# Two-block transformer kernel: pairs of further expert turns moved one place later in the expert loop

### What does this kernel compute?

```python
D_MODEL, SEQ, DEPTH = 1024, 256, 2
N_EXPERTS, TOP_K, EXPERT_FF = 64, 8, 256

def moe_ffn(h, router_w, router_bias, w_gate, w_up, w_down, ws_gate, ws_up, ws_down):
    ...
    _, eidx = lax.top_k(jnp.where(emask, sel, -jnp.inf), TOP_K)
    ...
    def run_block(args):
        e, toks, ws = args
        xb = x_pad[toks]
        hb = jax.nn.silu(xb @ w_gate[e]) * (xb @ w_up[e])
        return (hb @ w_down[e]) * ws[:, None]
    ...
    return (routed + shared).reshape(B, S, D)

def first_block(x, c, ...):
    for l in range(DEPTH):
        ...
        y = token_mixer(h, ...)
        x = layer_norm(ALPHA * x + gate1 * y, ln1_g[l], ln1_b[l])
        h = x * (1 + scale2) + shift2
        y = moe_ffn(h, ...)
        x = layer_norm(ALPHA * x + gate2 * y, ln2_g[l], ln2_b[l])
    return x
```

### Which lines change?

The places of the further pairs move from 2, 5, 8, ..., 47 to 3, 6, 9, ..., 45 and 47. There are still 16 of them, and the fixed experts keep their order.

```diff
         def spills(b):
-            return b % 3 == 2
+            return b % 3 == 0 and b > 0 or b == PAIRS - 1
```

### Where does the old version spend its time?

The page is one execution under the profiler, slowest core; times in us unless marked ns, Lnnn a source line. Parts: engine busy times, 40 slices in busy tenths (PEclk is TensorE's granted clock), DMA queues, the critical chain, the costliest instruction groups (busy, mean ns, idle before and its releaser), DMA issues.

```text
span 3916.0 us, 44919 instructions
## 1 busy us (share of the span) xinstructions
PE 3444.2 (88%) x18567; PEld 2349.7 (60%) x18567; DVE 1592.3 (41%) x2727; ACT 779.3 (20%) x1138; POOL 600.0 (15%) x556
## 2 busy tenths in 40 slices
PE   7888999997878899999399968787989996878799
PEld 3755333432566334333298658775989865878498
DVE  2434233324434333232553265543545425654354
ACT  1211111110130111111232222111333313211132
POOL 4401333331630233333100000000000000000000
PEclk9888999998978899999699988898999997989899
DMA  7545999997744899999653310013555431000452
GB/s 276 211 187 229 392 386 390 381 382 267 273 170 171 340 385 384 380 381 370 217 195 128 124 43 1 22 45 117 194 177 182 142 104 63 1 22 10 152 178 92
DMA packets 305397, 799.16 MB, mean 204 GB/s; under 512 B 57031, under 2 KB 155869, under 8 KB 251309
## 3 DMA queue, kind: packets, MB, share of 16 engines
q1 hardware_dynamic: 245804, 727.16, 49.3%
q0 software_dynamic: 58848, 67.05, 5.1%
q10 hardware_dynamic: 544, 2.10, 0.1%
HBM read 989.01 MB, written 53.48 MB: 266 GB/s over the span
## 4 chain that ended last, share of the span: by engine, by line
PE 42%; DVE 7%; ACT 1%; issue 1%; DMA 0%; SPq 0%; DVEq 0%; ACTq 0%
PE s_bank L2063 13%; PE s_bank L2101 6%; PE s_bank L2050 3%; PE s_bank L2037 3%; PE s_bank L2249 2%; PE s_bank L2129 2%; PE s_bank L2264 2%; PE s_bank L2360 2%; PE s_bank L2259 2%; PE s_bank L2370 1%; PE s_bank L2237 1%; PE s_bank L2326 1%; PE s_bank L2160 0%; PE s_bank L2335 0%; PE s_bank L2319 0%
## 5 line engine op out<-in xcount | busy, mean ns | idle before, releaser
L790 PE MATMUL f_bank<-f_ringA,f_arena 128*64 128x512 f32 x3072 | 688.5, 601 | 25.7 <-DMA f_ringA<-in_w_up,f_chosen 16.9
L790 PEld LDWEIGHTS f_bank<-f_ringA,f_arena 128*64 128x64 f32 x3072 | 216.1, 138 | 416.2 <-issue 415.0
L2063 PE MATMUL s_bank<-s_hT_high_parts,s_highA_parts 128*128 128x256 f32 x1408 | 403.4, 286 | 22.0 <-DVE s_hT_parts L2598 22.0
L2063 PE MATMUL s_bank<-s_hT_parts,s_highA_parts 128*128 128x256 f32 x1408 | 402.8, 286 | 0.0
L2063 PE MATMUL s_bank<-s_hT_high_parts,s_ringA_parts 128*128 128x256 f32 x1408 | 402.6, 286 | 0.0
L811 PE MATMUL f_bank<-f_ringB,f_arena 128*64 128x512 f32 x1536 | 346.2, 592 | 2.4 <-DVE f_arena L1584 2.1
L1569 DVE TENSOR_TENSOR f_arena<-f_arena,f_bank 128x256 f32<-128x256 f32 x96 | 58.8, 613 | 605.7 <-ACT f_arena L1177 605.7
L2063 PEld LDWEIGHTS s_bank<-s_hT_high_parts,s_highA_parts 128*128 128x128 f32 x1408 | 274.6, 195 | 24.7 <-issue 23.3
L2063 PEld LDWEIGHTS s_bank<-s_hT_parts,s_highA_parts 128*128 128x128 f32 x1408 | 274.7, 195 | 1.4
L2063 PEld LDWEIGHTS s_bank<-s_hT_high_parts,s_ringA_parts 128*128 128x128 f32 x1408 | 274.5, 195 | 0.0
L1096 ACT ACTIVATE f_arena<-f_bank 128x512 f32<-128x512 f32 (+1 forms) x266 | 144.7, 583 | 628.8 <-PE f_bank L771 353.7
(11 more groups left out here) (409 smaller groups left out, 5582.8 us busy)
## 6 DMA issues: line engine op xcount, KB each, us to landing
f_ringA<-in_w_gate SPq DMA_DIRECT2D x128, 1024.0 KB, 9.2
f_ringA<-in_w_up SPq DMA_DIRECT2D x128, 1024.0 KB, 12.0
f_ringB<-in_w_down SPq DMA_DIRECT2D x128, 1024.0 KB, 12.9
s_ringA<-in_ffn_in SPq DMA_DIRECT2D x88, 1024.0 KB, 7.7
f_ringA<-in_w_ada SPq DMA_DIRECT2D x46, 1024.0 KB, 8.4
s_arena<-in_ffn_out SPq DMA_DIRECT2D x44, 1024.0 KB, 6.6
s_ringA<-in_w_in SPq DMA_DIRECT2D x40, 1024.0 KB, 6.3
f_ringA<-in_w_in SPq DMA_DIRECT2D x28, 1024.0 KB, 9.9
```

The source lines that it names most:

```text
L790: last = mm(ps[j * CAP:(j + 1) * CAP, :].rearrange("p (h c) -> p h c", h=2), picked[:, b % 2, k, j * CAP:(j + 1) * CAP], gu[j][:, :, k, :] ...
L2063: last = mm(ps[:, t * S:(t + 1) * S], parts_of(wx[:, k, cs_]), parts_of(hx[:, k, :]), start=(k == 0 and x == 0), stop=(k == DT - 1 and x = ...
```

### How long did it take before?

| | |
|---|---|
| median of 3 runs | 3913.53 us |
| lowest, highest | 3910.14, 3918.25 us |
| the profiled execution, its own time | 3917.83 us |
| span of the profiled execution | 3916.0 us |
| mean granted TensorE clock, share of full speed | 0.922 |
| PE (TensorE matmul) busy | 3444.2 us (88%) |
| DVE (VectorE) busy | 1592.3 us (41%) |
| ACT (ScalarE) busy | 779.3 us (20%) |
| POOL (GpSimd) busy | 600.0 us (15%) |
| moved by the DMA engines | 799.16 MB, mean 204 GB/s |

### Faster or slower?

The edit hardly moved the run time (+0.37%).

The median of 7 runs rose from 3915.87 us (7 runs of before beside them) to 3931.58 us (3924.8 to 3933.95). The ratio is 1.0037, 95% interval 1.0026 to 1.0049: slower by 0.4%. The profiled execution has a span of 3930.9 us, 14.9 us more than before, at a mean granted clock of 0.921 (0.922 before).

The account below looks back on a forecast made before the run. It took TensorE as the limit nearly everywhere, except in the first pairs, where weights arrive too slowly. Terms: 2 x (5 + 2.5 - 8), about -1 us, plus 3 us, gave +2 us: 3915 us, range 3896 to 3931.

Parts of the forecast that it names:

- pair 5 would wait less once SyncE loads it: Early expert loop: pair 5, ahead of pair 4's down rows in one queue, loses perhaps 8 us of its 13.7 us wait.
- the second layer's loss of 13.7 us: Second layer, pair 5: 25.5 us between issues against 11.8 us for pairs 7 and 8, so 13.7 us lost.
- 5 us for the late down rows: Turn 3's down rows move behind pair 2's weights: about 2.5 us for 1.05 MB in each layer.
- 3 us for GpSimd's fetch of pair 3 meeting the shortage: Start of the expert loop: GpSimd's fetch of pair 3 now meets the first shortage, adding 3 us in all.
- pair 8 now loads, 5 us a layer: Pair 8 becomes a fixed pair, link-bound stretch 6.3 MB longer, asking back much of the 8 us: 5 us each layer.
- The rival named in the forecast: Pair 8 costs its full 15.1 - 11.8 plus waits at pairs 6, 7, early waits unchanged: about 3930 us; slower had 0.30.

### Why was the forecast too low?

The forecast was 3915 us, no change that can be told, from a sum of +2 us; measured were 3931.58 us against 3915.87 us, ratio 1.0037 (1.0026 to 1.0049), a small loss that stands clear of the noise. The measured time lies at the top of the range, 0.6 us above the stated 3931 us, in runs in which the kernel before stood 2.3 us higher than the 3913.53 us known when the forecast was made.

**The cause.** In the first pairs of each layer's expert loop, up to pair 8, the transfer of weights is the limit: a pair that loads needs 6.3 MB, 15 us at the 409 to 420 GB/s of the windows in and between the waits, and TensorE needs 11.8 us. The change gives this stretch more to move. From the SiLU of pair 0 to that of pair 9, both layers added, the DMA engines moved 95.5 MB before and 102.0 MB after; TensorE waited 26.0 us for weights before and 35.0 us after, and the stretch took 10.1 us longer. Two things bring the bytes in: place 8, which loaded nothing, now holds a fixed pair, and turn 3's down rows (the down weights of pair 1's second turn, 1.05 MB) land after the loop has begun. The time from the first SiLU to the last of both layers' loops, called the loop here, grew by 10.7 us (1138.2 to 1148.9 us). These runs set the parts of the change one by one:

| kernel | loop, us | time, us | ratio to before (95% interval) |
|---|---|---|---|
| before | 1138.2 | 3915.87 | 1 |
| turn 3's down rows late, all else as before | 1139.7 | 3917.85 | 1.0007 (0.9999 to 1.0016) |
| the pairs that GpSimd fetches at 3 and 6, all else as before | 1142.1 | 3920.94 | 1.0014 (1.0005 to 1.0022) |
| as changed, down rows early | 1144.8 | 3921.82 | 1.0016 (1.0006 to 1.0025) |
| as changed, place 8 loads nothing | 1148.1 | 3928.04 | 1.0028 (1.0016 to 1.0040) |
| place 8 loads, all else as before | 1148.8 | 3928.03 | 1.0030 (1.0018 to 1.0042) |
| the change | 1148.9 | 3931.58 | 1.0037 (1.0026 to 1.0049) |

The part whose undoing gives most back, of the two undone alone, is one that the diff does not show. SyncE issues in order, and pair 2's gate and up weights, now SyncE's, wait for pair 0, so turn 3's down rows behind them miss the nearly idle link ahead of the loop (0.78 MB moved there in the first layer instead of 1.83). With these down rows issued first again, the loop fell by 4.1 us and the time to 3921.82 us, ratio 1.0016 instead of 1.0037.

Place 8 as a pair that loads gave 10.6 us of loop in the old order, 7.4 us of them at pair 8 itself and 3.2 us ahead of it, where the schedule had not changed. On top of the other parts it gave only 0.8 us of loop (3.5 us by the medians, with intervals that overlap), and 2.7 us with the down rows early. The bytes of the parts add up: in the stretch up to pair 9 the late down rows alone brought 2.0 MB and place 8 alone 4.3 MB, and the change brought 6.5 MB. The times do not: 2.0 MB of late down rows cost 1.5 us with the old places and 5.9 us with the places 3 and 6. Why they cost more there is open.

The last 3.9 us, ratio 1.0014, stay with the places 3 and 6 of the two fetched pairs alone. One trace's loop scatters by about 3 us, but the interval of the ratio (1.0005 to 1.0022) excludes 1. The trace of that run shows new waits of 2.5 and 2.0 us for pair 4's down rows, which now stand behind pair 5's gate and up weights in SyncE's queue, while the waits for gate and up weights did not grow. No run moved those rows alone, so that they are the cause is not shown.

**Right: the shape.** The forecast said that pair 5 would wait less once SyncE loads it, by 8 us a layer. It did, by 4.9 and 9.8 us (18.17 to 13.27 and 25.47 to 15.66 us into the pair), 14.7 of the 16 us. That the sum came so near is in part luck: the forecast took the second layer's loss of 13.7 us for both layers, and the first layer's was only 6.4 us. Pair 2 saved 2.5 us more.

**Nearly right: pair 3.** The forecast added 5 us for the late down rows and 3 us for GpSimd's fetch of pair 3 meeting the shortage. Pair 3 took 4.0 and 5.8 us longer, 9.9 us for these 8. With the down rows early again 6.4 us of that went and 3.5 us stayed, so both terms were near.

**Wrong: what is asked back.** The step "pair 8 now loads, 5 us a layer" was mis-sized, and stood in the wrong place. Pairs 6, 7 and 8 together took 6.5 us more in the first layer and 10.9 us in the second, 17.5 us for the 10; pair 6 alone took 4.8 and 8.5 us, pair 8 only 1.2 and 0.3 us. That is the whole gap: savings of 17.2 us, against 9.9 and 17.5 us, with 0.6 us of small waits behind pair 9, are the 10.7 us.

The reason is in how the 8 us were booked as a gain that only pair 8 would ask back. Before, pair 5 waited 10.6 us in the second layer while the link moved 418 GB/s, pair 6's weights among the rest, and pairs 6 and 7 then did not wait. With the places 3 and 6 alone, where place 8 still loads nothing, pair 5 took 4.7 and 9.8 us less than before and pair 6 took 5.1 and 11.0 us more: pair 6 took the whole gain back, without pair 8. One part of it the forecast named and put at nothing: it said that pair 5's weights would stand ahead of pair 4's down rows, but charged no wait for those rows. After the change TensorE waits 2.8 and 1.3 us for them, within pair 6's time, and in the first layer the down product behind that wait took 5.35 us instead of 3.60, at a granted clock of 0.79 in the 8 us window that holds it.

Two other runs show waits that move in the same way. Holding SyncE's transfers for pairs 4 and 7 back until the fetch ahead of them had landed cut the time into pair 3 from 23.12 to 19.73 us in the first layer, but pair 4 then took 18.97 us instead of 11.82, and the loop grew to 1154.9 us. And with the late down rows alone in the old order, pair 2 took 5.6 us more in the first layer, and pair 3 took 6.0 us less.

**The rival named in the forecast** was the full price of pair 8 (15.1 - 11.8 us) plus waits at pairs 6 and 7, about 3930 us. Its time came true, and so did its waits at pairs 6 and 7. But pair 8 paid 1.2 and 0.3 us, and the early waits, assumed unchanged, did change, so that its time came so near is in part luck.

That two queues share the link is in the Trainium skill, "DMA: Bandwidth & Descriptors", section "Queues, rings and completion order": each DMA engine goes round-robin between the queues that have work. The runs agree as far as they go: keeping SyncE's next pair off the link cut the time into the fetched pair 3 by 3.4 us in the first layer. In that run the pair behind it paid 7.2 us, so there the sharing decided who waits, and ending it gained nothing.

Of the 14.9 us between the two profiled spans 4.2 us lie outside the loop, in code that did not change; such parts differ by as much between the traces (the part behind the last loop took 2047.5 to 2053.1 us in all eight), so they are left as scatter. The medians differ by 15.7 us, 10.2 to 19.2 by the interval: the loop's 10.7 us lie inside it, at its lower end.

### What carries over to other kernels?

While the link is the limit, count the bytes that must land before each pair can start, from the last moment at which the link was idle. A shorter wait at one pair is no gain if the next one waits in its place: with the places of the two fetched pairs changed alone, pair 5 took 4.7 and 9.8 us less, and pair 6 took 5.1 and 11.0 us more. When a load moves to an in-order queue, look at what stood behind it there: a transfer that used to fill an idle link can end up behind a wait, as turn 3's down rows did. And do not add up the times of causes that share one resource: here the new places with the late down rows cost 9.9 us of loop, place 8 as a loading pair in the old order 10.6 us, and all of them together 10.7 us.

### What was not expected of the hardware?

GpSimd's indirect fetches and SyncE's plain transfers filled the link alike. In a 12 us window of the kernel before in which GpSimd's queue moved half of the bytes (2.5 of 5.0 MB, second layer, 1338 to 1350 us) the rate was 418 GB/s, and it was 418 GB/s in one after the change in which that queue moved a seventh (0.7 of 5.0 MB, 1396 to 1408 us). The Trainium skill, "DMA: Bandwidth & Descriptors", section "Bandwidth", measures 425 GB/s for a single core's load of 16 MB. The 409 to 420 GB/s of the windows in and between the waits agree with it.
